# Layer 1's mixer passes in fewer gather groups, with shared weight chunks and full-width input rows

### Which function is being tuned?

```python
def peer_ffn(x, w_q, subkeys, u_tab, v_tab):        # 8 heads, 16 experts each, tables of 16384 x 1024
    def block(xb):                                   # xb: one tile of 128 tokens
        q = (xb @ w_q).reshape(n, 8, 2, 128)
        s = jnp.einsum('nhpc,pkc->nhpk', q, sk)
        sv, si = lax.top_k(s, 16)
        cand = sv[:, :, 0, :, None] + sv[:, :, 1, None, :]
        ...
        eid = ...                                    # 16 of 16384 experts for each token and head
        gw = jax.nn.softmax(fv, axis=-1)
        u = u_tab[eid]                               # gathered rows of 4 KB
        act = gelu(jnp.einsum('nhkd,nd->nhk', u, xb))
        return jnp.einsum('nhk,nhkd->nd', gw * act, v_tab[eid])
    return lax.map(block, x.reshape(2, 128, 1024)).reshape(1, 256, 1024)

def rglru_mixer(zr, conv_w, conv_b, w_a, b_a, w_x, b_x, lam):
    gate, xr = zr[..., :768], zr[..., 768:]
    xr = causal_depthwise_conv4(xr) + conv_b
    r = sigmoid(block_diag(xr, w_a) + b_a);  i = sigmoid(block_diag(xr, w_x) + b_x)
    a = exp(-8 * r * softplus(-lam));        u = sqrt(1 - a * a) * (i * xr)
    h = scan(a, u)                                   # along the 256 tokens
    return h * gelu(gate)

for i in range(2):
    z = x @ (mlstm_w_in, rglru_w_in)[i]              # rglru_w_in: 1024 x 1792 (gate 768, xr 768, xq 256)
    mix = concat([mixer(z), cross_attention(z[..., -256:], mem)]) @ w_out[i]
    x = layer_norm(ALPHA * x + mix)
    x = layer_norm(ALPHA * x + peer_ffn(x, ...))
```

### Which lines change?

Work that is computed stays the same; its order, the chunks and their buffers change.

- The input projection of layer 1's mixer no longer takes chunks of 256 columns by all 1024 rows (rows of 1 KB in memory) but chunks of 256 rows by 1024 columns (`r.xq`, rows of 4 KB) and 256 rows by 768 columns (`r.g`, rows of 3 KB, 768 KB a chunk). Their products are summed over the chunks in the accumulator banks of the tile and no longer in the small rotating tiles.
- Three of the four `r.xq` chunks stay in their slots from tile 0 to tile 1. The chunks of query heads 3, 4 and 5 serve both tiles; heads 6 and 7 are computed for both tiles at once. In all, the list of this stage goes from 38 chunks of 1024 KB to 24 of 1024 KB and 8 of 768 KB.
- A pass takes steps j = 8 to 12, with most of TensorE's part in 3.7 steps, and tile 0's starts two steps later (J = 10); tile 1's still starts at J = 16. VectorE gets one more place in a step (behind six rows). The pieces of a pass stand closer together, and the chunks of a pass pass through two slots in turn.
- Intermediates that lay in ring slot 5 move to other places, so that slot 5 holds chunks too.

```diff
--- before.py
+++ after.py
@@ -47,7 +47,11 @@
 ROUND = 12582912.0
 
 RING, SLOT = 6, 2112
-STAGE_SLOTS, GATE_SLOT, SCRATCH_SLOT = 4, 4, 5
+SHARED_SLOTS = {"r.xq0.0": 0, "r.xq1.0": 1, "r.xq2.0": 2, "r.xq3.0": 3, "r.ai": 4,
+                "r.g0.0": 5, "r.g1.0": 3, "r.g2.0": 5, "r.g3.0": 3, "wout1.0.0": 5, "wout1.0.1": 3, "wout1.0.2": 5, "wout1.0.3": 3,
+                "wq1.0.0": 5, "wq1.1.0": 3, "wq1.2.0": 5, "wq1.3": 3, "r.xq3.1": 5, "r.g0.1": 0, "r.g1.1": 1, "wq1.4": 2, "r.g2.1": 5, "r.g3.1": 0,
+                "wq1.5": 1, "wout1.1.0": 5, "wout1.1.1": 0, "wout1.1.2": 5, "wout1.1.3": 0, "wq1.6": 5, "wq1.7": 0,
+                "wq1.0.1": 3, "wq1.1.1": 2, "wq1.2.1": 1}
 BANKS = 4
 HI_SLOTS = 6
 U_SLOTS = V_SLOTS = 8
@@ -114,33 +118,34 @@
     peer(0, between=2)
     w = A["rglru_w_in"][0]
 
-    def recurrent(t, part):
-        if part == "in":
-            for c in range(3):
-                columns(f"r.x{c}.{t}", w, RG_W + 256 * c, 256)
-            columns(f"r.q.{t}", w, 2 * RG_W, 256)
-        elif part == "gate":
-            for c in range(3):
-                columns(f"r.g{c}.{t}", w, 256 * c, 256)
-        else:
-            for c in range(4):
-                rows(f"wout1.{t}.{c}", A["w_out"][1], 256 * c, 2)
-
-    def heads(t, a, b):
-        for h in range(a, b):
-            columns(f"wq1.{h}.{t}", A["peer_w_q"][1], 256 * h, 256)
-
-    recurrent(0, "in")
+    def inputs(t, a, b):
+        for c in range(a, b):
+            plan.append((f"r.xq{c}.{t}", w[2 * P * c:2 * P * c + 2 * P, RG_W:2 * RG_W + XA_W].rearrange("(k p) n -> p k n", p=P), P, 2, RG_W + XA_W))
+
+    def gates(t, a, b):
+        for c in range(a, b):
+            plan.append((f"r.g{c}.{t}", w[2 * P * c:2 * P * c + 2 * P, 0:RG_W].rearrange("(k p) n -> p k n", p=P), P, 2, RG_W))
+
+    def outputs(t):
+        for c in range(4):
+            rows(f"wout1.{t}.{c}", A["w_out"][1], 256 * c, 2)
+
+    def heads(*names):
+        for name in names:
+            columns(f"wq1.{name}", A["peer_w_q"][1], 256 * int(name[0]), 256)
+
+    inputs(0, 0, 4)
     plan.append(("r.ai", None, P, 4, 448))
-    recurrent(0, "gate")
-    recurrent(0, "out")
-    heads(0, 0, 4)
-    recurrent(1, "in")
-    heads(0, 4, 6)
-    recurrent(1, "gate")
-    heads(0, 6, 8)
-    recurrent(1, "out")
-    heads(1, 0, 8)
+    gates(0, 0, 4)
+    outputs(0)
+    heads("0.0", "1.0", "2.0", "3")
+    inputs(1, 3, 4)
+    gates(1, 0, 2)
+    heads("4")
+    gates(1, 2, 4)
+    heads("5")
+    outputs(1)
+    heads("6", "7", "0.1", "1.1", "2.1")
     for l in range(DEPTH):
         ffn(l, 0)
...
@@ -1123,6 +1118,14 @@
         STEPS = DEPTH * NJ
         DVE_FROM = 12
 
+        HEADS = (("0.0", 14, 0, 3), ("1.0", 14, 8, 11), ("2.0", 15, 12, 15), ("3.0", 16, 2, 5), ("4.0", 17, 14, 15), ("5.0", 18, 12, 15),
+                 ("6", 19, 12, 15), ("3.1", 20, 2, 5), ("4.1", 20, 6, 9), ("7", 20, 12, 15), ("5.1", 21, 2, 5), ("0.1", 21, 8, 11),
+                 ("1.1", 22, 2, 5), ("2.1", 22, 10, 13))
+        PASS = (2, PR_HEADS)
+
+        def head_chunk(name):
+            return name if name[0] in "012" else name[0]
+
         def on_dve(J, k):
 
             return J == STEPS - 1 and k >= DVE_FROM
@@ -1207,43 +1210,51 @@
 
         def pe_recurrent(t, j, k):
 
-            if (j, k) == (8, 13):
+            if (j, k) == (8, 7):
                 pe_tokens("xrt", t)
-            elif j == 9 and k in (1, 4, 9):
-                if k == 1:
-                    wait_features("xrt", t)
-                pe_recurrent_columns(t, f"r.x{(1, 4, 9).index(k)}")
-            elif (j, k) == (9, 11):
-                pe_recurrent_columns(t, "r.q")
-            elif j == 10 and k in (2, 4, 6):
-                pe_gate_pair(t, k // 2 - 1)
-                if t and k == 6:
+            elif j == 8 and k in (9, 11, 13, 15):
+                pe_input_piece(t, (k - 9) // 2)
+            elif j == 9 and k in (1, 2):
+                pe_tile_scores(t, k - 1)
+            elif j == 9 and k in (4, 6, 8, 10):
+                pe_gate_piece(t, k // 2 - 2)
+            elif j == 9 and k in (11, 12, 13):
+                pe_gate_pair(t, k - 11)
+                if t and k == 13:
                     release("r.ai")
-            elif j == 10 and k in (8, 10):
-                pe_tile_scores(t, k // 2 - 4)
-            elif j == 11 and k in (2, 5, 9):
-                pe_recurrent_columns(t, f"r.g{(2, 5, 9).index(k)}")
-            elif (j, k) == (12, 1):
+            elif (j, k) == (10, 4):
                 pe_tile_turned(t)
-            elif (j, k) == (12, 5):
+            elif (j, k) == (10, 9):
                 pe_tile_attention(t)
-            elif j == 13 and k in (1, 3, 5, 7):
+            elif j == 11 and k in (0, 2, 4, 6):
                 pe_mix_piece(t, k // 2)
-            elif (j, k) == (13, 14):
+            elif (j, k) == (11, 11):
                 pe_tokens("xp1", t)
 
-        def pe_second_heads(t, j, k):
-
-            for h in range(PR_HEADS):
-                first = ((14, 0), (14, 8))[h] if h < 2 else (13 + h, 7 if 8 * t + 13 + h == NJ else 12)
-                if (j, k) == first:
-                    w = chunk(f"wq1.{h}.{t}", TE)
-                    if h == 0:
-                        wait_features("xp1", t)
-                    pe_query(1, h, t, w)
-                    release(f"wq1.{h}.{t}")
-                elif (j, k) == (first[0], first[1] + 3):
-                    pe_query_scores(1, h, t)
+        def pe_second_heads(J, k):
+
+            for name, at, k_query, k_scores in HEADS:
+                if J != at:
+                    continue
+                h, t = int(name[0]), name[2:]
+                if k == k_query:
+                    w = chunk(f"wq1.{head_chunk(name)}", TE)
+                    if name == "0.0":
+                        wait_features("xp1", 0)
+                    if name == "6":
+                        wait_features("xp1", 1)
+                    if t:
+                        pe_query(1, h, int(t), w)
+                    else:
+                        pe_columns(f"pq1.{h}", w, x_fm)
+                    if name not in ("3.0", "4.0", "5.0"):
+                        release(f"wq1.{head_chunk(name)}")
+                elif k == k_scores and t:
+                    pe_query_scores(1, h, int(t))
+                elif k == k_scores:
+                    pe.wait_ge(act_steps, count_of(f"read pq1.{h}"))
+                    o = open_tile(f"ps1.{h}")
+                    scores(1, o, h, range(TT)).then_inc(pe_steps, TE.step(f"tile ps1.{h}"))
 
         def pe_peers():
...
@@ -1298,17 +1309,18 @@
                 if t == 0:
                     act_lam()
                 act_sqrt(f"peer0.{t}", ln_std[:, t:t + 1])
+                act_plain("xrt", t)
+                act.wait_ge(pe_steps, count_of(f"tile r.xq.{t}"))
+                act.copy(xq_of(t), acc_half(t, 1)[:, 2 * P:4 * P].rearrange("p (a b) -> p a b", a=2)).then_inc(act_steps, AC.step(f"read r.q.{t}"))
             elif j == 9:
-                o = tile_of(AC, f"r.q.{t}")
-                act.copy(xq_of(t), o[:, 0:2 * P].rearrange("p (a b) -> p a b", a=2)).then_inc(act_steps, AC.step(f"read r.q.{t}"))
+                act_tile_exps(t)
+                act_gates(t)
             elif j == 10:
-                act_gates(t)
-                act_tile_exps(t)
+                act_decays(t)
+                act_tile_turned(t)
+                act_factor(t)
+                act_tile_attention(t)
             elif j == 11:
-                act_decays(t)
-            elif j == 12:
-                act_tile_turned(t)
-            elif j == 13:
                 act_sqrt(f"mix1.{t}", ln_std[:, t:t + 1])
                 act_plain("xp1", t)
                 act_x_row(1, t)
...
@@ -1500,25 +1514,26 @@
 
         def dve_recurrent(t, j, at):
 
-            if j == 9:
-                dve_peer_ln(0, t, (4, 8, "select", 12).index(at))
-            elif j == 10 and at in (4, 8, 12):
+            if j == 9 and at in (4, 8):
+                dve_peer_ln(0, t, at // 2 - 2)
+                dve_peer_ln(0, t, at // 2 - 1)
+            elif j == 10 and at in (4, 6, 8):
                 if t == 0 and at == 4:
                     dve_softplus()
-                dve_recurrent_conv(t, at // 4 - 1)
+                if at == 4:
+                    dve_recurrent_inputs(t)
+                if at == 6:
+                    dve_tile_maxima(t)
+                dve_recurrent_conv(t, at // 2 - 2)
+            elif (j, at) == (11, 4):
+                dve_tile_shares(t)
+            elif (j, at) == (11, 8):
+                dve_input_factor(t)
             elif (j, at) == (11, 12):
-                dve_tile_maxima(t)
-            elif (j, at) == (12, 4):
-                dve_tile_shares(t)
+                dve_recurrent_input(t)
+                dve_recurrent_scan(t)
+                dve_recurrent_out(t)
             elif (j, at) == (12, 8):
-                dve_input_factor(t)
-            elif (j, at) == (13, 4):
-                dve_recurrent_input(t)
```

(150 more changed lines are left out.)

### What does the profiler show before the change?

One profiled execution on the slowest core, in us unless ns is written; L12 is line 12 of the kernel. 1 busy time (PEld: TensorE's weight loads), 2 busy tenths in 40 slices (PEclk: granted clock), 3 DMA queues, 4 the chain that ended last, 5 costly groups with the idle time before them and its releaser, 6 DMA issues.

```text
span 2724.2 us, 27700 instructions
## 1 busy us (share of the span) xinstructions
PE 2436.2 (89%) x9460; PEld 1586.7 (58%) x9460; DVE 1649.8 (61%) x3363; ACT 904.0 (33%) x1800; POOL 1115.5 (41%) x1242
## 2 busy tenths in 40 slices
PE   9998978778988789887888788998999999999999
PEld 7864534324534345443344335887878878886787
DVE  1357657676766676575677556547855555557653
ACT  1122212222321212312121224436854454446543
POOL 0026756766766665666667761005500000034000
PEclk9999999889999999999999899999999999999999
DMA  7359999999999999999999996545045555442453
GB/s 253 118 196 406 401 399 409 409 393 400 409 394 396 405 402 400 404 395 398 407 394 409 404 408 240 179 166 163 17 163 185 187 177 183 172 155 93 158 183 123
DMA packets 337822, 786.65 MB, mean 289 GB/s; under 512 B 23300, under 2 KB 187092, under 8 KB 337684
## 3 DMA queue, kind: packets, MB, share of 16 engines
q0 software_dynamic: 150208, 546.77, 50.9%
q1 hardware_dynamic: 186224, 237.62, 26.0%
q10 hardware_dynamic: 1252, 0.50, 0.1%
HBM read 783.76 MB, written 1.05 MB: 288 GB/s over the span
## 4 chain that ended last, share of the span: by engine, by line
PE 51%; DMA 23%; DVE 12%; POOL 6%; issue 4%; ACT 2%; SPq 0%; DVEq 0%; ACTq 0%; POOLq 0%
PE ps L337 32%; DMA arena<-in_peer_u,arena 17%; PE acc L337 17%; POOL arena L1582 6%; DMA arena<-in_peer_v,arena 6%; DVE arena L1473 3%; DVE arena L1396 1%; DVE arena L1402 1%; DVE arena L1398 1%; DVE arena L1400 1%; PE ps L2086 1%; DVE arena L1394 1%; DVE arena L1431 0%; DVE arena L1435 0%; DVE arena L1437 0%
## 5 line engine op out<-in xcount | busy, mean ns | idle before, releaser
L337 PE MATMUL acc<-arena 128*128 128x512 f32 (+2 forms) x1678 | 768.8, 602 | 172.7 <-DMA arena<-in_peer_v,arena 90.5
L1473 DVE CUSTOM_DVE_ANT_0 arena<-arena,acc 128x1024 f32<-128x1024 f32 x384 | 459.2, 1219 | 336.3 <-DMA arena<-in_peer_u,arena 333.3
L337 PEld LDWEIGHTS acc<-arena 128*128 128x128 f32 x1678 | 313.1, 200 | 592.7 <-issue 461.6
L1582 POOL DMA_INDIRECT arena<-in_peer_u,arena x512 | 483.4, 944 | 301.1 <-DVE arena L1473 126.0
L1582 POOL DMA_INDIRECT arena<-in_peer_v,arena x512 | 490.2, 957 | 226.5 <-issue 127.1
L367 DVE TENSOR_TENSOR lo_ring<-ring,hi_ring 128x2048 fp32r<-128x2048 f32 x136 | 310.4, 2291 | 166.3 <-ACT hi_ring L359 162.7
L337 PE MATMUL ps<-x_fm,ring 128*128 128x128 f32 (+1 forms) x2080 | 337.4, 323 | 6.5 <-DMA ring<-in_peer_w_q 2.8
L337 PEld LDWEIGHTS ps<-x_fm,ring 128*128 128x128 f32 x2080 | 310.6, 194 | 50.1 <-issue 19.9
L337 PE MATMUL ps<-arena 128*128 128x512 f32 (+7 forms) x720 | 281.3, 535 | 61.3 <-ACT arena L1364 30.2
L337 PE MATMUL ps<-hi_ring,x_hi 128*128 128x512 f32 x704 | 287.8, 409 | 9.6 <-DVE k_mem L2196 5.9
L359 ACT CAST hi_ring<-ring 128x2048 fp32r<-128x2048 f32 x136 | 258.2, 1912 | 71.0 <-DMA ring<-in_ffn_w 71.0
(11 more groups left out here) (417 smaller groups left out, 2582.9 us busy)
## 6 DMA issues: line engine op xcount, KB each, us to landing
ring<-in_ffn_w SPq DMA_DIRECT2D x132, 1024.0 KB, 5.3
ring<-in_peer_w_q SPq DMA_DIRECT2D x24, 1024.0 KB, 17.3
ring<-in_rglru_w_in SPq DMA_DIRECT2D x14, 1024.0 KB, 21.6
ring<-in_mlstm_w_in SPq DMA_DIRECT2D x12, 1024.0 KB, 5.1
ring<-in_w_out SPq DMA_DIRECT2D x12, 1024.0 KB, 9.2
arena<-in_peer_u,arena POOLq DMA_INDIRECT x512, 13.1
arena<-in_peer_v,arena POOLq DMA_INDIRECT x512, 13.1
ring<-in_cv_w_in SPq DMA_DIRECT2D x8, 1024.0 KB, 6.4
```

The costliest lines, as they stand in the source:

```text
L337: return pe.matmul(o, l, r, start=first, stop=last)
L1473: dve.tensor_tensor_reduce(r, r, x_row(i, t), 1.0, 0.0, ALU.mult, ALU.add, dots[b][:, k:k + 1]).then_inc(dve_steps, VE.step(f"u used {g}"))
L1582: pool.indirect_dma_start(ring_[:, g % slots, :], None, table, bass.IndirectOffsetOnAxis(ix[J % 4][:, k:k + 1].bitcast(U32), 0), element_o ...
```

### What were the times without the change?

| | before |
|---|---|
| time, median of 3 executions | 2724.91 us (2724.89 to 2725.02) |
| profiled execution: its own time, its span | 2726.08 us, 2724.2 us |
| PE busy | 2436.2 us (89% of the span) |
| DVE busy | 1649.8 us (61%) |
| ACT busy | 904.0 us (33%) |
| POOL busy | 1115.5 us (41%) |
| gathered rows (queue q0) | 546.77 MB |
| everything on the hardware queue q1, mostly weights | 237.62 MB |
| mean granted TensorE clock | 0.968 |

### Faster or slower?

Faster: a run takes 0.83% less time than it did.

| | before | after |
|---|---|---|
| time, median | 2724.93 us (2724.89 to 2725.02) | 2702.29 us (2700.65 to 2705.92) |
| ratio to before | | 0.9917, 95% interval 0.9905 to 0.9929 |
| span of the profiled execution | 2724.2 us | 2701.3 us |
| last gather issued | 1642.6 us | 1618.5 us (24.1 us earlier) |
| from there to the end of the span | 1081.6 us | 1082.8 us |

The kernel became 22.6 us faster, and all of it lies in the stage of the gathers. The work behind it took as long as before.

What follows compares the result with a forecast made beforehand. From about 200 to 1640 us the DMA engines were taken to set the pace, at 402 GB/s, with TensorE runner-up. Fewer bytes and wider rows (-25 us) plus crowding (+5 us) gave -20 us: 2704 us, range 2692 to 2726 us.

Steps and rivals of the forecast that it cites:

- Bytes at the queue's rate: In the gather stage, 8.4 MB fewer weights save 21 us at 402 GB/s, 24 us at the weights queue's 2.9 us/MB.
- Rows of 3 and 4 KB instead of 1 KB: The 11.5 MB of weights in wider rows cost like the gathers, 0.3 us less per MB, saving another 3 to 4 us.
- wide chunks land soon enough: In the passes, about 11 us from slot release to use; w_out's 4 KB rows landed in 9.3 us, so these about fit.
- Crowded passes give back about 5 us: In two passes with closer pieces, a few stalls longer than the v ring absorbs cost about 5 us.
- A stall of up to 8 us of TensorE is absorbed by the ring of v rows: In the gather stage, 8 v rows hold 22 us, 13.2 us in flight, so stalls up to some 8 us are absorbed.
- The sum, -20 us: Over the gather stage, 25 us gained from bytes and wider rows, less 5 us for crowding: -20 us.
- The strong case against, TensorE starving the gathers for 64 us: TensorE stalls some 8 us beyond ring slack at four places per pass, ending near 2764 us; chance of slower 0.09.

### Why was the prediction right?

The main cause is the 8.39 MB of weights that no longer pass through the DMA engines. In the stage of the gathers these engines are full, 402 GB/s before and 403 GB/s after, and other engines hold it back only in a few slow slices (what the slices of 5 us below 385 GB/s lack against 409 GB/s is an estimated 8.0 us before and 11.0 us after, of some 1440 us), so bytes left out are time. Both directions were measured: the kernel before, with these bytes never loaded and nothing else changed, took 2700.67 us, 24.3 us less than its 2725 us; the changed kernel with the bytes loaded again took 2721.97 us, 19.7 us more than its 2702.29 us. The gain also comes where the bytes go: of the 24.1 us by which the last gather came earlier, 23.5 us were won in the last 12 of the 32 steps, and there 7.0 MB of the 8.39 MB are saved.

Point by point:

- **Bytes at the queue's rate, 21 to 24 us: right.** The share of the engines' time that the weights' queue took for each MB before the change (2.9 us) is what the kernel before gained for each MB left out (24.3 us for 8.39 MB). The mean rate of 402 GB/s would have given 21 us. Put back into the changed kernel the bytes cost 2.3 us for each MB; about 3 us of that difference stay open.
- **Rows of 3 and 4 KB instead of 1 KB, 3 to 4 us for the cheaper transfer: right.** By the times of its packets the weights' queue took 2.90 us for each MB in packets of 1 KB and 2.50 to 2.55 us in those of 3 and 4 KB, some 4 us for the 11.5 MB. What the forecast used as a condition only, that wide chunks land soon enough, has a price too: with the same chunks loaded in rows of 1 KB the changed kernel took 2710.42 us, 8.1 us more. The last three gate chunks of tile 0 then landed whole 13.6 to 16.2 us after their issue and no longer 8.2 to 9.3 us; TensorE waited for chunks three times, up to 4.9 us, and behind the first two waits the gathers fell to 206 GB/s.
- **Crowded passes give back about 5 us: of the right size, as far as is shown.** The changed kernel and the kernel before without the 8.39 MB issued their last gather at the same 1618.5 us. So what the wide rows gave, some 4 us by the packets' times, the denser passes took. The slow slices say 3 us (11.0 against 8.0 us). With half of the projections' products left out, which the kernel before computes as well, the last gather came 4.1 us earlier. All three are indirect: no run changes the places alone. Whoever takes the 9.2 us by which narrow rows delay the last gather as the whole worth of the wide rows gets 9 us for the passes, but about half of these 9.2 us are waits that narrow rows cause in the dense passes.
- **A stall of up to 8 us of TensorE is absorbed by the ring of v rows: not borne out in the dense passes.** With narrow rows the stalls were 4.0 us and shorter (6.1 us in all), and yet the slow slices grew by an estimated 5.0 us. From the end of the longest stall, at 738 us, to 795 us TensorE had no gap but the second stall of 0.8 us, so it could not catch up; that this is the reason is argued and not tested.
- **The sum, -20 us against -22.6 us measured.** The terms for bytes and rows, 21 to 24 and 3 to 4 us, were put at 25 us; their upper ends, 28 us, are what was measured and estimated. With 28 - 5 = 23 us the sum would have met the measured 22.6 us.
- **The strong case against, TensorE starving the gathers for 64 us: did not come.** TensorE was busy without a gap for 50 us at a time and the gathers kept 405 GB/s there (at 1000 to 1050 us); only in shorter pieces of tile 0's pass did they fall to 282 to 335 GB/s. Why the one stretch costs nothing and the others do was not tested.

The Trainium skill, "DMA: Bandwidth & Descriptors", section "Why small descriptors are slow (HBM only)", says that a packet costs about 3 cycles beside its bytes at 32 to a cycle. By that page, as an estimate, 1 KB takes 35 cycles and 4 KB 131, so narrow rows would cost 7% more for each byte. The trace agrees in direction: before the change the queue with mostly 1 KB rows took 2.9 us for each MB and the gathers' 4 KB rows 2.5 us, 13% apart (2.86 and 2.53), and within the weights' queue of the changed kernel packets of 1 KB took 2.90 us and packets of 4 KB 2.50 us for each MB, 16% apart. The measurement is the larger, and the other numbers here rest on it.

### What carries over to other kernels?

In a stage where the DMA engines are full, price a change by its bytes at the share of the engines' time that their own queue shows, before anything else; here that gave 24 us, against 24.3 us when the bytes were left out of the old schedule and 19.7 us when they were put back into the new one. When pieces of work are packed closer together, look at both sides: the landing time of a chunk against the time from its slot's release to its use, and slices of a few microseconds in which the engine in the middle has no gap, since a mean over 50 us hides them. Where a part of the time is unchanged (here the first 20 of 32 steps), look first at how much of the saving lies in it: here 1.06 of 8.39 MB, worth 3 us. The rest can be a gain and a cost that cancel (here the wide rows and the denser passes). Leaving the bytes out of the old schedule shows what the saving alone is worth.

### What did the runs show of the hardware?

- Beside saturated gathers, a chunk of 1 MB in rows of 1 KB that had the queue to itself landed in 16.1 to 17.3 us, one in rows of 4 KB of w_out in 9.2 to 9.5 us, and 768 KB in rows of 3 KB in 8.2 to 9.3 us: the rows' length changed the landing time by nearly two, far more than the 16% by which it changed the engines' time for each byte.
- Company on the queue changes it as much. The chunks of 1 KB rows took 21.6 us in the median over all, and of five chunks in rows of 4 KB three that were issued within 13 us took 26.6 to 34.4 us, the other two 9.3 and 9.5 us.
- Up to J = 6, at some 430 us, the five kernels without repeated chunks started each step within 1.8 us of each other, while the part behind the gathers took between 1079.0 and 1082.8 us in six profiled executions of the same code. Effects of a few microseconds in an early stage are better read from a landmark in it than from the whole time.
